# A decoder layer with gathered experts: the loops start at unit 3, the late queries stand in unit 2, and more of the query weights are loaded in the front

## The edit

- The loops begin at unit 3 (six turns of two units), and units 3 and 4 are no longer unrolled.
- All eight late queries (heads 4 to 7 of both tiles) and the spreading of the second norm's rows stand in unit 2, which is cut into eight groups of two slots.
- `first_slots` covers three units; place 3 of `arena` is used from the last slot of unit 2 on.
- The weights of head 5 lie in four pieces of 2, 3, 2 and 1 of their 8 rows; three of the pieces (6 rows) are loaded in the front, into scratch that is no longer needed there. Of head 6, one row is loaded in the front and seven later. Before, the pieces of head 5 had 2 rows each: one was loaded in the front, one just ahead of the first gathers (as now), two behind 210 us, and head 6 was loaded whole after them.
- There is one buffer for queries instead of two, and some scratch tiles (`side_rest`, `one_hot`, `ln1_rows`) lie elsewhere.

```diff
@@ first_slots
-    ring = [13, 5, 14, 15, 10, 11, 0, 1, 2, 4, 8, 9, 12, 6, 7]
-    return start + grow + [9, 12, 6, 7] + 2 * ring + ring[:13] + [3]
+    return start + grow + [9, 12, 6, 7, 13, 5, 14, 15, 10, 11, 0, 1, 2, 4, 8, 3]
@@ build_layer
-    LOOP_FIRST, LOOP_TURNS = 5, 5
+    LOOP_FIRST, LOOP_TURNS = 3, 6
-    LN2_UNIT = 4
-    LATE_QUERIES = {4 * 2 + 1 + n: (n % 2, 4 + n // 2) for n in range(2 * (PEER_HEADS - 4))}
+    LATE_QUERIES = [(n % 2, 4 + n // 2) for n in range(2 * (PEER_HEADS - 4))]
-        PEER_QS = 2
+        PEER_QS = 1
-        side_scores, side_rest = view(mid, 2560, 2, N_KEYS), view(mid, 2816, 2, N_KEYS)
+        side_scores, side_rest = view(mid, 2560, 2, N_KEYS), view(mid, 2304, 2, N_KEYS)
-        one_hot = view(scores_two, 0, 2, 16, 16)
+        one_hot = view(mid, 2048, 2, 16, 16)
-        ln1_rows = causal[:, 0:P]
+        ln1_rows = sin_cos[:, 0:P]
@@ head_weights
             if h == 5:
-                places_of = ((bias_rows, 0), (mix, 512), (big, 0), (big, 512))
-                return [view(tensor, first, KT // 4, 2 * P) for tensor, first in places_of]
+                places_of = ((bias_rows, 0, 2), (mix, 256, 3), (scores_two, 0, 2), (causal, 0, 1))
+                return [view(tensor, first, rows, 2 * P) for tensor, first, rows in places_of]
+            if h == 6:
+                return [view(mid, 2816, 1, 2 * P), view(wq_homes, 0, KT - 1, 2 * P)]
@@ slot_groups, groups_done
-                if u < 2:
+                if u < LOOP_FIRST:
                     sizes = (2,) * 8
...
@@ sync
             sp.dma_start(decay, cum_store[SSD_HEADS:, :].partition_broadcast(P)).then_inc(cum_rows_in, 16)
+            sp.wait_ge(keys_selected, 1)
+            load_part(5, 2)
+            load_part(5, 3)
+            wait_job(sp, ("pv", 0))
+            load_part(6, 0)
             wait_job(sp, ("logits", 1, 3))
             load_head(1)
...
             load_part(5, 0)
-            wait_job(sp, ("peer_q", 1, 1))
-            for n in range(2, 4):
-                load_part(5, n)
             wait_job(sp, ("peer_q", 1, 2))
-            load_head(6)
+            load_part(6, 1)
             load_head(7)
@@ tensor
-            for u in range(2, LOOP_FIRST):
-                for g in range(4):
-                    now = LATE_QUERIES.get(4 * u + g)
-                    if now:
-                        queries(*now)
-                    if u == LN2_UNIT:
-                        spread_ln2(g)
-                    sum_group(u, g)
-                    if now:
-                        scores_of_keys(*now)
-                    elif (u, g) == (2, 0):
-                        scores_of_keys(1, 3)
+            before = (1, 3)
+            for g, now in enumerate(LATE_QUERIES):
+                sum_group(2, g)
+                scores_of_keys(*before)
+                queries(*now)
+                before = now
+            scores_of_keys(*before)
+            for part in range(4):
+                spread_ln2(part)
             add_residual(0)
@@ scalar
-            for u in range(2, LOOP_FIRST):
-                exp_gate(act, u + 1)
-                for g in range(4):
-                    weigh_slots(u, u % 2, g)
...
+            exp_gate(act, 3)
+            weigh_slots(2, 0, 0)
+            take_queries(1, 3)
+            take_scores(1, 2)
+            before = (1, 3)
+            for g, now in enumerate(LATE_QUERIES):
+                if g + 1 < len(slot_groups(2)):
+                    weigh_slots(2, 0, g + 1)
+                take_scores(*before)
+                take_queries(*now)
+                before = now
+            take_scores(*before)
+            for part in range(4):
+                take_ln2(part)
@@ vector, select_keys
+                    if t == TILES - 1:
+                        dve.sem_inc(keys_selected, 1)
```

More of the change, by code:

```diff
@@ L252, in build_layer @@
         ln1_rows_in, ln1_again_ready = sem("ln1_rows_in"), sem("ln1_again_ready")
+        keys_selected = sem("keys_selected")
         consts_ready, ident_step = sem("consts_ready"), sem("ident_step")
@@ L339, in head_row @@
         def head_row(h, k):
-            pieces = head_weights(h)
-            each = KT // len(pieces)
-            return pieces[k // each][:, k % each, :]
+            for piece in head_weights(h):
+                if k < piece.shape[1]:
+                    return piece[:, k, :]
+                k -= piece.shape[1]
         def weight_rows(name, k, width=512):
@@ L393, in groups_done @@
         def groups_done(u, g):
-            if isinstance(u, int) and u < 2:
+            if isinstance(u, int) and u < LOOP_FIRST:
                 return 8 * u + g + 1
-            return 4 * u + 8 + g + 1
+            return 4 * u + 4 * LOOP_FIRST + g + 1
         def exp_gate(act, u):
@@ L412, in load_part @@
                 pieces = head_weights(h)
-                rows = peer_wq[h].rearrange("p (s k n) -> s p k n", s=len(pieces), k=KT // len(pieces))
-                sp.dma_start(pieces[n], rows[n]).then_inc(w_in_sem[f"wq{h}"], 16)
+                first = sum(piece.shape[1] for piece in pieces[:n])
+                rows = peer_wq[h].rearrange("p (k n) -> p k n", k=KT)[:, first:first + pieces[n].shape[1], :]
+                sp.dma_start(pieces[n], rows).then_inc(w_in_sem[f"wq{h}"], 16)
             def load_head(h):
@@ L1669, in name_experts @@
                 link(copy(pos_ijf[:, :, part], pos_ij[:, :, part]))
-                oh = view(scores_two, 0, 2, n, side)
+                oh = view(mid, 2048, 2, n, side)
                 for s in range(2):
```

## What the kernel has to compute

```python
# 256 tokens, width 1024, 8 heads, 128 x 128 = 16384 experts, 16 of them for each token and head
def peer(h, wq, k1, k2, u, v):
    q = (xt @ wq).reshape(ntok, 8, 2, 128)               # queries, 1024 x 2048 weights
    s1 = einsum('nhd,kd->nhk', q[:, :, 0], k1)            # scores of the keys, two sides
    s2 = einsum('nhd,kd->nhk', q[:, :, 1], k2)
    v1, i1 = top_k(s1, 16); v2, i2 = top_k(s2, 16)
    cand = (v1[..., :, None] + v2[..., None, :]).reshape(ntok, 8, -1)
    cidx = (i1[..., :, None] * 128 + i2[..., None, :]).reshape(ntok, 8, -1)
    best, pos = top_k(cand, 16)
    eidx = take_along_axis(cidx, pos)                     # experts
    gate = softmax(best)
    act = gelu(einsum('td,tkd->tk', x, u[eidx])) * gate   # one dot for each token and expert
    return einsum('tk,tkd->td', act, v[eidx])
...
x = layer_norm(alpha * x + token_mix(x, ...), ln1_g, ln1_b)
out = layer_norm(alpha * x + peer(x, ...), ln2_g, ln2_b)
```

## Baseline

| | |
|---|---|
| median of 3 runs | 775.52 us (775.05 to 776.58) |
| the profiled execution: own time, span | 774.77 us, 773.0 us |
| busy: PE, DVE, ACT, POOL | 555.3, 547.5, 459.4, 281.4 us |
| moved | 301.02 MB, of which 268.45 MB in the gathers' queue (q0) |
| chain that ended last | DMA 51%, PE 24%, DVE 10%, issue 7%, ACT 5% |
| DMA waits in that chain | gathers into `arena`, 47% and 3% |

### One profiled run, no edit

The page is one execution under the profiler, slowest core; times in us unless marked ns, Lnnn a source line. Parts: engine busy times, 40 slices in busy tenths (PEclk is TensorE's granted clock), DMA queues, the critical chain, the costliest instruction groups (busy, mean ns, idle before and its releaser), DMA issues.

```text
span 773.0 us, 10554 instructions
## 1 busy us (share of the span) xinstructions
PE 555.3 (72%) x3386; PEld 465.2 (60%) x3386; DVE 547.5 (71%) x1401; ACT 459.4 (59%) x822; POOL 281.4 (36%) x271
## 2 busy tenths in 40 slices
PE   8999999999998797766363746365555546555685
PEld 5486497877897696666363646354555546455541
DVE  1788479999965758594958585858576767667476
ACT  0235238878785757675665657474756566565653
POOL 0000014346534343525353434344444444444420
PEclk9999999999999898877776766876776776787799
DMA  8995049999999999999999999999999999999995
GB/s 309 387 394 223 27 145 386 425 419 421 421 416 422 419 421 420 422 419 421 421 422 423 422 421 422 422 421 422 421 424 422 422 421 422 423 421 422 421 422 223
DMA packets 50570, 301.02 MB, mean 389 GB/s; under 512 B 5316, under 2 KB 5988, under 8 KB 17128
## 3 DMA queue, kind: packets, MB, share of 16 engines
q0 software_dynamic: 37296, 268.45, 83.7%
q1 hardware_dynamic: 12056, 28.26, 9.8%
q10 hardware_dynamic: 1184, 3.88, 1.3%
HBM read 299.51 MB, written 1.06 MB: 389 GB/s over the span
## 4 chain that ended last, share of the span: by engine, by line
DMA 51%; PE 24%; DVE 10%; issue 7%; ACT 5%; POOL 2%; DVEq 0%; POOLq 0%; ACTq 0%
DMA arena<-in_expert_uv,expert 47%; PE bank L573 7%; PE bank L754 7%; DMA arena<-in_expert_uv,last_rows 3%; PE bank L698 3%; PE bank L717 2%; ACT arena L1148 2%; PE bank L597 2%; POOL arena L533 2%; ACT weight L1138 1%; PE bank L565 1%; DVE arena L1741 1%; DVE big L1424 1%; DMA arena<-in_w_idx 1%; PE bank L666 1%
## 5 line engine op out<-in xcount | busy, mean ns | idle before, releaser
L754 PE MATMUL bank<-ident,arena 128*128 128x128 f32 x1920 | 301.2, 329 | 203.3 <-ACT arena L1148 202.5
L533 POOL DMA_INDIRECT arena<-in_expert_uv,expert x253 | 272.7, 1078 | 456.1 <-PE bank L754 235.1
L1741 DVE SCALAR_TENSOR_TENSOR arena<-x_sb,arena 128x1024 f32<-128x1024 f32 x256 | 306.9, 1224 | 155.6 <-DMA arena<-in_expert_uv,expert 151.9
L754 PEld LDWEIGHTS bank<-ident,arena 128*128 128x128 f32 x1920 | 282.0, 174 | 224.1 <-ACT arena L1148 220.4
L1148 ACT ACTIVATE arena<-arena,weight 128x1024 f32<-128x1024 f32 x240 | 257.0, 1138 | 2.2
L1133 ACT ACTIVATE gelu<-dots 128x4 f32<-128x4 f32 (+2 forms) x80 | 16.3, 204 | 202.7 <-DVE arena L1741 197.6
L1138 ACT ACTIVATE weight<-gelu,gate 128x1 f32<-128x1 f32 x256 | 56.4, 285 | 3.7
L573 PE MATMUL bank<-arena,x_t 128*128 128x512 f32 (+1 forms) x128 | 52.2, 559 | 1.2 <-DMA arena<-in_w_idx 0.9
L573 PEld LDWEIGHTS bank<-arena,x_t 128*128 128x128 f32 x128 | 24.1, 194 | 23.3 <-issue 20.0
L784 PE MATMUL bank<-arena,mid 128*128 128x512 f32 x58 | 27.0, 604 | 3.9 <-ACT mid L1145 2.8
L698 PE MATMUL bank<-arena,big 128*128 128x512 f32 x64 | 28.6, 594 | 0.0
(11 more groups left out here) (257 smaller groups left out, 572.6 us busy)
## 6 DMA issues: line engine op xcount, KB each, us to landing
arena<-in_w_in SPq DMA_DIRECT2D x5, 2048.0 KB, 21.0
arena<-in_w_out SPq DMA_DIRECT2D x2, 2048.0 KB, 19.2
arena<-in_expert_uv,expert POOLq DMA_INDIRECT x253
wq_homes<-in_peer_wq SPq DMA_DIRECT2D x2, 1024.0 KB, 20.2
mix<-in_peer_wq SPq DMA_DIRECT2D x2, 1024.0 KB, 14.0
x_sb<-in_w_q ACTq DMA_DIRECT2D x1, 1024.0 KB, 10.0
ln_gb<-in_w_q ACTq DMA_DIRECT2D x1, 1024.0 KB, 12.6
x_sb<-in_x SPq DMA_DIRECT2D x1, 1024.0 KB, 17.1
```

What stands on the lines that cost most here:

```text
L533: pool.indirect_dma_start(out=arena[:, slot * SLOT:(slot + 1) * SLOT], out_offset=None, in_=expert_uv, in_offset=bass.IndirectOffsetOnAxis ...
L754: last = mm(banks[2 * tile + k // 4][:, (k % 4) * P:(k % 4 + 1) * P], lhsT=arena[:, at + k * P:at + (k + 1) * P], rhs=ident[:, :], is_tran ...
L1741: ins = stt(rows, x_rows[:, bass.ds(tile * D_MODEL, D_MODEL)], 1.0, rows, ALU.mult, ALU.mult, accum_out=dots[:, parity, j:j + 1])
```

## Timing with the edit

New time over old: 1.0111, so slower.

The changed kernel takes 784.19 us (784.08 to 784.49), against 775.28 us before: slower, with a ratio of 1.0111 (95% interval 1.0099 to 1.0123). The experiments are compared with 775.87 us, the median of 20 executions of the kernel before on their chip. The profiled execution took 784.49 us, with a span of 782.8 us.

What follows compares the result with a forecast made beforehand. The kernel was taken as bound by its DMA engines from about 130 us. Gains of 1.55 us (bytes moved to the front) and 0.3 us (earlier loops) sum to about -1.8 us: 773.7 us, range 772.0 to 776.2.

Steps and rivals of the forecast that it cites:

- Bytes moved to the front: 655 KB of weight rows move from behind 210 us to about 80 us: 1.55 us less, front should not grow.
- The wait for the last key score: At unit 2's end VectorE waits some 8 us ahead of routing unit 4, against 20 us of transfers to land.
- TensorE "keeps pace with some slack": From about 130 us, in the DMA-bound routed part, VectorE, ScalarE and TensorE keep pace with some slack.
- The strongest way to the other side: Eight late queries in unit 2 with the late score empty the gather queue once, some 4 us: about 777.8 us.
- the early start of the loops: Loops starting two units earlier may lift 420 GB/s to 422 over some 80 us, a gain of 0.3 us.

## Review

### Why the prediction was wrong

**The main cause.** The kernel became 8.9 us slower because TensorE stood far behind when VectorE, ahead of unit 3, waited for the last key score. With a late query behind each pair of slots TensorE needs 5.77 us for a pair, while the rows of a pair land in 4.96 us; the eight pairs of unit 2 are 46.2 us of work, and TensorE began them only 22.8 us before VectorE ended its last dot of that unit (222.56 and 245.4 us). VectorE waited 25.8 us for the sixteenth key score, the pause between two requests of GpSimd grew to 23.6 us and lay too late, the gathers ran dry at about 282 us, and the DMA engines moved nothing from 284 to 292 us. With the refilling this is 12.4 us of transfers lost. With half of each late query left out, and the waits as they are, the DMA traffic had no hole (421 GB/s from 230 to 310 us, where the changed kernel moved 355) and the kernel took 773.38 us, 2.5 us less than the kernel before on the same chip.

**Bytes moved to the front (right).** The prediction took 1.55 us for 655 KB less in the saturated part, and held that the front would not grow. With the early loads alone (with their new homes, the single query buffer and the moved scratch) the kernel took 774.07 us against 775.87 us, a ratio of 0.9975 (0.9966 to 0.9984), and the 1.55 us lie within it. The front did not grow in the changed kernel: its first gather was asked for at 113.58 us, at 113.68 us before.

**The wait for the last key score (the step that failed).** The prediction saw this wait, gave it 8 us, and set it against 20 us of rows still to land. The slack was not far off, although the gather at 265.83 us, from which it was read, is not the first slot of unit 4, as the prediction has it, but the last of unit 3: after the change, when nothing was asked for since 266.36 us, the transfers ran on until about 282 us, so about 16 us could be lost for nothing. The wait was mis-sized: it took 25.8 us. Some 8 us would do if TensorE were up to date at the last dot: a sum, a score, a query and a score are 1.75 + 0.45 + 3.57 + 0.45 = 6.2 us, and ScalarE's steps come on top. But it was not up to date. When VectorE ended the last dot of unit 2, at 245.4 us, TensorE was just ending its fourth late query (245.85 us), and four more pairs stood ahead of the last score: 4 x 5.77 = 23 us. The next request was through at 292.4 us, so that about 10 us were empty, and the rest of the 12.4 us went into refilling, where GpSimd took up to 2 us for one request.

**TensorE "keeps pace with some slack" (wrong in unit 2).** This is why the step failed. A late query costs 3.57 us, 32 records of 0.11 us, since each of its sixteen products leaves two records in the trace; a pair of slots costs 1.75 us and the scores 0.45 us. The trace before had little room for more: TensorE was busy 17.02 of 20 us at 230 to 250 us, with one query for every four slots, and its busy share of 72% over the whole span says nothing of that stretch. Its first sum of unit 2 and this stretch, in the kernel before:

```profile
222.66 4.22 PE L754 MATMUL bank<-ident,arena 128*128 128x128 f32 x32 [0.28 <-ACT arena L1148]
...
230.00:250.00 20.00, 17.02 (x147) 16.07 (x147) 10.89 (x28) 11.51 (x23) 8.39 (x8) 1.00 1.01 419
```

TensorE entered unit 2 late in both kernels: its first sum of that unit began at 222.66 us before the change and at 222.56 us after, behind the queries of unit 1. Eight pairs at 5.77 us from there end at 268.7 us, and the last score came at 269.67 us. That a pair takes longer than its rows is the smaller part of the wait, 8 x (5.77 - 4.96) = 6.5 us; the larger part is that all this work starts so late. The kernel with half of each late query bears this out: a pair took 3.98 us there, less than its rows, and VectorE still waited 12.1 us. Its eight pairs were 14.3 us shorter, and the wait was 13.7 us shorter. The granted clock was 1.00 (2.4 GHz) from 230 to 260 us, so that it is the work, not the clock.

**The strongest way to the other side (right in kind, too small).** The prediction named a gather queue that runs empty once, at a cost of 4 us and 777.8 us in all. It did run empty once, at three times that cost, and the range ended at 776.2 us.

**What the early start of the loops did.** The prediction took 0.3 us for loops that start two units earlier, from 420 GB/s lifted to 422. So little is not resolved here: from 310 to 360 us the changed kernel moved 422 GB/s and the kernel before 421, 0.1 us over this stretch. The loops' own form costs nothing that was seen: with units 3 and 4 unrolled, and the wait for all scores ahead of unit 3, the kernel took 784.62 us, as the changed kernel did with loops (784.19 us). With the loops back at unit 5, so that VectorE waits for one score at a time, and all late queries still in unit 2, it took 778.71 us. So the wait is worth 5.9 us of the loss, given the queries in unit 2. The rest, 2.8 us against the kernel before on the same chip (4.6 us with the gain of the early loads, where 5.0 us of transfers were lost), stays without it. By the trace of that kernel the queue of work in unit 2 reaches VectorE another way, which no run tested by itself: it then waited 17.3 us for a gate's exponentials, which ScalarE reached only behind the late queries. The Trainium skill says in "Trainium Architecture — The Big Picture", section "Inside one NeuronCore", that each engine has its own instruction stream and that they synchronize only through semaphores. The trace of that kernel agrees: the input of the exponentials was written at 251.3 us, and they began at 276.0 us, since they stand behind the late queries in ScalarE's stream.

**What stays open.** A loss of 12.4 us and a gain of 1.55 to 1.8 us make some 10.7 us; the medians are 8.9 us apart and the spans of the two traces 9.8 us. About 1.2 us of the rest lie at the very end: from 310 us on both kernels moved 422 GB/s until 40 us before their ends, and in these last 40 us 338 GB/s after the change and 325 before. Why the last unit ends so no run tells; the other kernels moved between 322 and 333 there.

### What to carry to other kernels

Work that is moved into one stage has to be added up there, per engine and per item that arrives: two slots and a query were 5.77 us of TensorE against 4.96 us of transfers, and a share of busy time over the whole span hides that. The time at which the engine enters the stage counts as much: even at 3.98 us for two slots the last score came 12.1 us too late. A wait placed ahead of a loop for "everything so far" costs the backlog of the engine that produces the last item, so read where that engine stands at that time in the trace before sizing the wait. To free a saturated stretch, move bytes into an idle one: 655 KB were worth 1.8 us (1.2 to 2.6) with the loops, the groups and the late queries left as they were.

### What the runs showed of the hardware

A long pause in the requests does not by itself empty the gathers. GpSimd paused for 21.8 us in the kernel with half queries and for 23.6 us in the changed one; the first lost nothing (421 GB/s from 230 to 310 us) and the second 12.4 us. In both, 64 slots had been asked for when the pause began, but the requests began again at 276.39 us in the first and at 290.87 us in the second, where the transfers had run out at about 282 us. The traffic then needed about 12 us from its return to be back at 420 GB/s. The first four requests behind the hole took 1.56 to 1.99 us each instead of 0.94 us; requests as long stand in the same kernel without a hole (1.98, 1.79 and 1.99 us from 198.13 us on). In both stretches VectorE formed its dots without a break; whether that is the reason no run shows.
